# Reordering one load queue at the boundary between two token groups

## The edit

Three things change. At the boundary, the queue's order goes from "x of D, fourth slab, x of E, fifth slab" to "fourth slab, x of D, fifth slab, x of E"; the squares of C and D get other products to wait for. The small constants are loaded late in group one's first gate and up stage instead of at the start. And the final tile's eight chunks are scaled and stored in four pairs instead of one, three pairs and one.

```diff
                 if paired:
-                    if c % 2 == 0 or c == DC - 1:
-                        n = 1 if c in (0, DC - 1) else 2
-                        lo = c + 1 - n
+                    if c % 2:
+                        n, lo = 2, c - 1
...
-                        store_chunks(t, lo, n, "act" if lo in (1, 5) else "sp")
+                        store_chunks(t, lo, n, "act" if c % 4 == 3 else "sp")
...
-        load_const(convw[:, :, :], convw_d[:, :, :], ("c_convw",), 1)
-        load_const(pscale[:, :], pscale_d[:, :], ("c_pscale",), 2)
-        load_const(invc[:, :, :], invc_d[:, :, :], ("c_invc",), 3)
...
-        marks = {"scale": [[op for op in S.all if op.name == "gu"][-20]]}
+        marks = {"load": [[op for op in S.all if op.name == "gu"][-60]], "scale": [[op for op in S.all if op.name == "gu"][-20]]}
+        load_const(convw[:, :, :], convw_d[:, :, :], ("c_convw",), 1, after=marks["load"])
+        load_const(pscale[:, :], pscale_d[:, :], ("c_pscale",), 2)
+        load_const(invc[:, :, :], invc_d[:, :, :], ("c_invc",), 3)
...
-        def last_product():
-            return [[op for op in S.all if op.name == "gu"][-1]]
+        def product(k):
+            return [[op for op in S.all if op.name == "gu"][k]]

         def hook_d():
             load_x(Dt, 4, "pool")
             initial_norm(Dt, late=6000.0, step=300.0, behind=marks["D"])

-        initial_norm(C)
+        def hook_e():
+            load_x(E, 4, "pool")
+            initial_norm(E, late=6000.0, step=300.0, behind=product(-1))
+
+        initial_norm(C, behind=product(-1))
...
-        gateup(1, [C, Dt, E], 5, hooks={
-            2: lambda: marks.update(D=last_product()), 3: hook_d, 4: lambda: load_x(E, 4, "pool"),
-            5: lambda: initial_norm(E, late=6000.0, step=300.0, behind=last_product())})
+        gateup(1, [C, Dt, E], 5, hooks={3: lambda: marks.update(D=product(-3)), 4: hook_d, 5: hook_e})
```

More of the change, by code:

```diff
@@ L805, in build_program, with load_const @@
             t.sq = []
-        def load_const(dst, src, reg, k, eng="sp"):
-            S.add(eng, lambda e: e.dma_start(out=dst, in_=src), writes=[reg], dma_key=("c", k), name="ldc", nbytes=16384)
+        def load_const(dst, src, reg, k, eng="sp", after=()):
+            S.add(eng, lambda e: e.dma_start(out=dst, in_=src), writes=[reg], dma_key=("c", k), name="ldc", nbytes=16384,
+                  extra_deps=after)
         def load_x(t, n=2, eng="sp", after=()):
```

## What the kernel has to compute

```python
x = x + 0.5 * swiglu(rms_norm(x, norm_ffn1), ffn1_w_gate, ffn1_w_up, ffn1_w_down)
h = rms_norm(x, norm_mix)
v, gate_b, gate_c, u = split(h @ w_in)                # 4 x 512 channels
y_a = gate_b * causal_depthwise_conv(gate_c * v, conv_w)
y_b = grouped_linear(trailing_mean(u) - u, pool_w) * pool_scale
x = x + concat(y_a, y_b) @ w_out
x = x + 0.5 * swiglu(rms_norm(x, norm_ffn2), ffn2_w_gate, ffn2_w_up, ffn2_w_down)
return rms_norm(x, norm_final)                        # D_MODEL 1024, D_FF 2816
```

## Where the time went without the edit

| What | us |
| --- | --- |
| time before, median of 3 runs | 1125.05 (1124.26 to 1125.41) |
| profiled execution: its own time | 1123.42 |
| profiled execution: span of the slowest core (core 1) | 1121.8 |
| TensorE busy in that span | 1101.4 (98%) |
| VectorE, ScalarE, GpSimd busy | 413.1, 309.2, 55.8 |
| TensorE waiting for ScalarE's squares at the start (line 834) | 10.2 |
| TensorE waiting for a weight load (line 464) | 2.7, one wait |
| last five multiplications of tile E (line 533), from 1116.62 us | 2.56 |

### Its profile

The page is one execution under the profiler, slowest core; times in us unless marked ns, Lnnn a source line. Parts: engine busy times, 40 slices in busy tenths (PEclk is TensorE's granted clock), DMA queues, the critical chain, the costliest instruction groups (busy, mean ns, idle before and its releaser), DMA issues.

```text
span 1121.8 us, 17460 instructions; the slowest of 8 cores (1115.4 to 1121.8 us)
## 1 busy us (share of the span) xinstructions
PE 1101.4 (98%) x6388; PEld 626.0 (56%) x6388; DVE 413.1 (37%) x811; ACT 309.2 (28%) x640; POOL 55.8 (5%) x109
## 2 busy tenths in 40 slices
PE   6999999999999999999999999999999999999997
PEld 2654444444444444444446766675666676666666
DVE  3321112248773222132453222122787732222226
ACT  5411121124543114111253211111344521112123
POOL 3000000000100000000010000000000000000000
PEclk9999999999999999999999999999999999999999
DMA  9993221751862645326492662305508616323123
GB/s 198 183 156 64 52 52 27 117 89 35 137 131 39 116 76 130 54 39 113 97 232 62 112 130 52 53 12 107 123 1 132 132 31 120 65 53 53 26 52 152
DMA packets 20915, 101.12 MB, mean 90 GB/s; under 512 B 2784, under 2 KB 3040, under 8 KB 14816
## 3 DMA queue, kind: packets, MB, share of 16 engines
q0 software_dynamic: 15120, 84.97, 42.9%
q1 hardware_dynamic: 5280, 14.49, 3.7%
q10 hardware_dynamic: 432, 0.54, 0.1%
HBM read 171.27 MB, written 9.47 MB: 161 GB/s over the span
## 4 chain that ended last, share of the span: by engine, by line
PE 94%; DMA 4%; DVE 1%; ACT 0%; issue 0%; SPq 0%; POOL 0%; DVEq 0%; ACTq 0%; POOLq 0%
PE ps L464 85%; PE ps L472 9%; DMA ring<-wst 2%; DMA xs<-xT 1%; DMA outT<-xs 1%; PE ps L855 0%; DVE xs L538 0%; PE ps L512 0%; PE ps L834 0%; DVE xs L533 0%; ACT L519 0%; SPq L815 0%; ACT rstd L519 0%; ACT sq L832 0%; POOL xs L815 0%
## 5 line engine op out<-in xcount | busy, mean ns | idle before, releaser
L464 PE MATMUL ps<-hb,ring 128*128 128x512 bf16 (+2 forms) x3800 | 653.4, 334 | 2.7 <-DMA ring<-wst 2.7
L464 PEld LDWEIGHTS ps<-hb,ring 128*128 128x128 bf16 x3800 | 372.1, 98 | 279.1 <-issue 5.5
L464 PE MATMUL ps<-hid,ring 128*128 128x512 bf16 (+2 forms) x1808 | 327.2, 342 | 0.0
L562 DVE TENSOR_TENSOR hid<-silu,ps 128x512 bf16<-128x512 f32 (+2 forms) x226 | 128.3, 570 | 417.5 <-PE ps L464 383.7
L464 PEld LDWEIGHTS ps<-hid,ring 128*128 128x128 bf16 x1808 | 176.9, 98 | 146.1
L559 ACT ACTIVATE silu<-ps 128x512 f32<-128x512 f32 (+2 forms) x226 | 113.4, 504 | 435.5 <-PE ps L464 390.6
L486 ACT ACTIVATE sq<-xs 128x512 bf16<-128x512 f32 (+2 forms) x151 | 77.1, 527 | 277.2 <-DVE xs L619 236.9
L619 DVE SCALAR_TENSOR_TENSOR xs<-ps,xs 128x512 f32<-128x512 f32 (+2 forms) x80 | 46.9, 586 | 164.1 <-PE ps L464 160.6
L445 POOL DMA_DIRECT2D ring<-wst x98 | 52.0, 540 | 997.8 <-PE ps L464 786.9
L538 DVE SCALAR_TENSOR_TENSOR hb<-xs,gains_sb,rstd 128x512 bf16<-128x512 f32 (+2 forms) x128 | 70.1, 614 | 29.1 <-ACT rstd L522 29.0
L472 PE MATMUL ps<-hb,ring 128*128 128x512 bf16 (+2 forms) x456 | 80.0, 331 | 0.0
(11 more groups left out here) (51 smaller groups left out, 217.4 us busy)
## 6 DMA issues: line engine op xcount, KB each, us to landing
ring<-wst POOLq DMA_DIRECT2D x46, 1024.0 KB, 12.3
ring<-wst POOLq DMA_DIRECT2D x32, 704.0 KB, 7.2
ring<-wst POOLq DMA_DIRECT2D x8, 768.0 KB, 10.3
outT<-xs SPq DMA_DIRECT2D x12, 512.0 KB, 8.8
xs<-xT SPq DMA_DIRECT2D x10, 512.0 KB, 10.2
ring<-wst POOLq DMA_DIRECT2D x12, 256.0 KB, 15.4
xs<-xT POOLq DMA_DIRECT2D x4, 512.0 KB, 21.1
xs<-xT POOLq DMA_DIRECT2D x2, 528.0 KB, 5.8
```

What stands on the lines that cost most here:

```text
L464: ins = pe.matmul(banks[bank][:, 0:W], lhsT=l, rhs=r, start=(i == 0), stop=(i == n - 1))
L562: S.add("dve", lambda e, si=si, bu=bu, W=W, t=t, f=f: e.tensor_tensor(out=hid_ap(t, f), in0=silu[:, si, 0:W], in1=banks[bu][:, 0:W], op=AL ...
```

## Timing with the edit

The edit hardly moved the run time (-0.44%).

The changed kernel takes 1119.85 us (median) against 1125.18 us before: a ratio of 0.9956 with a 95% interval of 0.9942 to 0.9969; by that ratio it is 5.0 us less (3.5 to 6.5 us). In the two profiled executions the slowest core's span went from 1121.8 us (core 1) to 1118.1 us (core 0).

A forecast was written before the change was run, and what follows sets the result against it. The fifth slab of gate and up weights was taken to bound the kernel at the group boundary. Removing 2.7 us of wait and 1.85 us of slower products, together 4.5 us, from 1125.05 gave 1120.5 us, range 1118.6 to 1123.0.

The forecast's parts named there:

- 2.7 us of waiting: At the group boundary on core 1, TensorE's wait for the fifth slab goes: about 2.7 us.
- 1.85 us of slower products behind it: After the wait on core 1, 32 products took 8.75 us against 6.9 us expected; the 1.85 us goes.
- the early fourth slab: At the boundary, the fourth slab leaves at about 553 us; with the other reason, the fifth lands some 10 us earlier.
- the fifth tile's x moved back: At the boundary, 1 MB goes from ahead of the fifth slab; with the other reason, it lands some 10 us earlier.
- the second tile's update and then for a store: In GpSimd's queue, what the fourth tile's x was said to wait for before its issue at 562.95 us.
- The margin: At the boundary, the fifth slab was to land some 10 us earlier, against 2.7 us needed.
- The way to the other side: Boundary: fourth slab delays fourth tile's x, TensorE waits some 6 us, about 1126.5 us; slower by over 0.2%: chance 0.06.
- What was counted as nothing: Constants and the third tile's squares, said to lie off the path, and the four final pairs: no saving counted.
- The 0.3 us: At the end, the four pairs save perhaps 0.3 us of VectorE but store a larger last piece; not counted.
- about 1.9 us of spread between cores: Between core spans, about 1.9 us of difference was not expected to go, the start above all.

## Afterwards

### Why the prediction was right, and where its steps were not

**The cause.** Before, TensorE waited 1.1 to 3.5 us for the fifth gate and up slab on five of the eight cores, the slowest among them, because in GpSimd's queue the slab stood behind 1 MB of the fifth tile's x that was first read at 601.4 us, nearly 12 us after the slab was wanted (589.8 us). With that x put behind the fifth slab, and nothing else changed, the kernel took 1119.63 us, ratio 0.9960 (0.9946 to 0.9973) to the kernel before, which took 1124.1 us beside it; the whole change gave a ratio of 0.9956. That is the main cause, and this run shows it.

**The size.** The prediction took off 4.5 us: 2.7 us of waiting and 1.85 us of slower products behind it. Measured were 5.0 us (3.5 to 6.5 us). That sum came from one core, and the cores do not all lose time in the same way. On core 1 before, the 32 products after a wait of 2.67 us took 8.75 us, because the granted clock fell. The stretches of that core before, with the granted clock in the column after TensorE's busy time:

```profile
592.45:593.50 1.05, 1.05 (x3) 0.55 1.13 269
593.50:595.00 1.50, 1.50 (x5) 0.50 1.03 229
595.00:596.50 1.50, 1.50 (x6) 0.67 0.71 147
596.50:598.00 1.50, 1.50 (x8) 1.00 0.19 38
```

A share of 0.50 is the lower level, 1.2 GHz; by 596.5 us the clock is back at 2.4 GHz. On core 6, in the same execution, the products behind a longer wait of 2.94 us ran at a share of 1.00 and took 7.07 us. So the wait was the common part and the clock an extra on some cores, and against those 7.07 us the clock cost 1.7 us on core 1, not 1.85.

**The step that failed: the early fourth slab.** The prediction named two reasons why the fifth slab would come sooner, the fourth slab's early departure and the fifth tile's x moved back, and put about 10 us on them together. The first is worth nothing. With the fourth slab alone moved forward the kernel took 1125.76 us, ratio 1.0011 (1.0001 to 1.0021). The prediction sent the slab off into GpSimd's idle stretch from 548 to 563 us and put no cost for that into its sum; but from 550 to 560 us the DMA engines were 93% and 94% busy, with the third slab and the stores of the first tile. The windows of core 1 before (the last two numbers are the busy share of the DMA engines and GB/s):

```profile
550.00:555.00 5.00, 5.00 (x25) 2.28 (x24) 4.52 (x7) 0.89 (x2) 0.00 (x0) 1.00 0.93 123
555.00:560.00 5.00, 5.00 (x25) 2.29 (x24) 3.25 (x7) 1.26 (x2) 0.00 (x0) 1.00 0.94 267
```

The prediction also had the fourth tile's x wait for the second tile's update and then for a store. The program places the x of the fourth and fifth tiles in the memory of the first tile alone, so stores of the first tile hold both of its loads back: before, the second and the third of them were issued at 553.29 and 554.61 us and landed 9.0 and 9.1 us later, and the loads left 0.6 us after that, at 562.95 and 564.31 us. The second tile's update, which ended at 562.6 us, has no part in it. With a slab beside them the four stores took 15.1 us to land instead of 8.8 us (medians), the fifth slab left 6.0 us later, and what its transfer gained (5.3 us) was spent. The Trainium skill, in "DMA: Bandwidth & Descriptors", section "Issuing engines are not separate DMA queues", says that transfers started by different engines run on the same 16 DMA engines and interleave; the slower stores agree with it.

**The margin was far smaller than said.** In the changed kernel the fifth slab landed at about 589.4 us on core 0, the slowest, 3 us earlier than on the slowest core before and not 10 us, where it was needed at 590.3 us; on core 7 TensorE waited 0.6 us for it. That the time still came out as forecast is luck: 3 us were just enough. With the fifth tile's x put back alone the margin on the slowest core was about 1.7 us and no core waited, so in these profiled executions the early slab took margin away.

**The way to the other side.** The prediction's rival had the early slab slow the stores and delay the fourth tile's x until TensorE waits some 6 us for it. The first part happened: that x left at 570.07 us in the changed kernel, 7 us later than before. The second did not. TensorE turned to the fourth tile only at 597.24 us, and did so without a wait.

**What was counted as nothing.** With the constants, the third tile's squares and the final pairs changed and the order left as it was, the kernel took 1124.51 us, ratio 1.0002 (0.9993 to 1.0011). That step held. The 0.3 us that the prediction thought the four pairs might save on VectorE were 0.06 us (2.56 us of multiplications before, 2.50 us after). Also right was that about 1.9 us of spread between cores would stay: the changed kernel's spans run from 1115.4 to 1118.1 us, 2.7 us apart, and the start explains it. On core 0 the first long run of products (x91) begins at 20.36 us and takes 17.23 us; the chain of waits of core 0:

```profile
20.36 17.23 PE ps L472 x91
37.59 3.49 PE ps L464 x32
```

and of core 6, the quickest:

```profile
18.76 16.23 PE ps L472 x91
34.99 3.49 PE ps L464 x32
```

By then core 0 is 37.59 - 34.99 = 2.6 us behind, of 2.7 us at the end: 1.6 us from a later start of these products and 1.0 us from a lower granted clock within them (last section).

### What to carry to other kernels

When a load comes late, list what stands ahead of it in its queue, with the time at which each piece is needed, and put behind it whatever is needed later; that alone carried this gain. An issuing engine that idles does not mean that the DMA engines do: a load moved into that time slows what already runs, and if an earlier piece of the same queue waits for those transfers, the advance is paid back. After such a change, work out the new margin (landing against need) on more than one core before calling the wait solved, on the slower core of each pair above all (next section).

### What the runs showed of the hardware that was not expected

**Pairs of cores.** Only about half of the cores of the kernel before lost this time, and they are not spread at random. In the 20 executions of it that the later ratios rest on, the cores 0 and 1, 2 and 3, 4 and 5, 6 and 7 make 80 pairs, and 79 of them have exactly one core with a span above 1118.5 us. In the profiled execution that core is the one that comes to the boundary later, counted from its own start: the third slab was issued at 547.97 us on core 1, which waited 2.67 us, and at 545.89 us on core 0, which did not wait, and the median of the four stores was 8.8 us against 6.7 us. That the two cores of a pair slow each other's transfers would fit this; no run here shows it.

**The clock after a wait.** The granted clock did not follow the length of the wait: after 2.67 us on core 1 TensorE fell to 1.2 GHz, after 2.94 us on core 6 of the same execution it did not.

**The clock without a wait.** On core 0 of the changed kernel TensorE was busy without a gap from 20.36 to 37.59 us, yet the windows show shares of 0.88 and 0.84 in the middle (granted clock after POOL's busy time):

```profile
24.00:28.00 4.00, 4.00 (x26) 2.44 (x24) 2.48 (x6) 1.11 (x2) 0.00 (x0) 0.88 1.08 170
28.00:32.00 4.00, 4.00 (x27) 2.67 (x25) 0.84 (x2) 0.77 (x2) 0.00 (x0) 0.84 1.06 171
```

Those 91 products took 1.0 us longer than on core 6, whose clock stayed at 1.00 there. It was not core 0 alone: in the same two windows cores 1, 2 and 3, which are the rest of its die, show 0.83 to 0.92, while cores 4 to 7 show 1.00. In windows of 1 us the share is 0.81 on all four cores from 27 to 30 us, neither of the two levels. None of the other five profiled executions shows it between 20 and 36 us, so nothing ties it to the change. Why it came is open.
